# Two single-pass products in place of one full-precision product for the head statistics of the second model

**Trace summary.** The page is one execution under the profiler, slowest core; times in us unless marked ns, Lnnn a source line. Parts: engine busy times, 40 slices in busy tenths (PEclk is TensorE's granted clock), DMA queues, the critical chain, the costliest instruction groups (busy, mean ns, idle before and its releaser), DMA issues.

```text
span 1967.4 us, 26718 instructions
## 1 busy us (share of the span) xinstructions
PE 1858.3 (94%) x8662; PEld 1453.7 (74%) x8662; DVE 1106.3 (56%) x1731; ACT 877.8 (45%) x1385; POOL 874.7 (44%) x1064
## 2 busy tenths in 40 slices
PE   7999989999999999999899999998999988999988
PEld 5666667887888788888788878886776656776756
DVE  5666647712762578677567217723675553675561
ACT  6667643412432355555434213323554533554441
POOL 3323246555766333334146555754443225443323
PEclk9999989999999999999999999998999989999999
DMA  4111124433442321112144334422212212222212
GB/s 151 60 60 53 54 58 152 160 92 113 153 138 96 96 65 60 59 54 64 54 139 164 103 107 136 154 95 85 75 65 65 65 43 86 64 75 59 70 44 75
DMA packets 49228, 175.32 MB, mean 89 GB/s; under 512 B 5472, under 2 KB 5600, under 8 KB 49136
## 3 DMA queue, kind: packets, MB, share of 16 engines
q1 hardware_dynamic: 42224, 148.98, 24.1%
q10 hardware_dynamic: 6912, 25.17, 3.7%
HBM read 172.03 MB, written 2.10 MB: 89 GB/s over the span
## 4 chain that ended last, share of the span: by engine, by line
PE 77%; DVE 10%; ACT 7%; issue 5%; POOL 1%; DMA 0%; DVEq 0%; ACTq 0%; SPq 0%; POOLq 0%
PE ps_g L233 22%; PE ps_g L237 21%; PE ps_g L240 21%; PE ps_zt L946 2%; PE ps_s L1436 1%; PE ps_o L1497 1%; ACT w_hi L205 1%; PE ps_o L494 1%; PE ps_o L974 1%; DVE scr L1610 1%; PE ps_zt L484 1%; PE ps_s L385 1%; DVE scr L1132 1%; PE ps_zt L476 1%; DVE scr L442 1%
## 5 line engine op out<-in xcount | busy, mean ns | idle before, releaser
L213 POOL TENSOR_TENSOR w_lo<-raw,w_hi 128x256 fp32r<-128x256 f32 x936 | 763.8, 847 | 903.7 <-ACT w_hi L205 903.1
L205 ACT ACTIVATE w_hi<-raw 128x1024 fp32r<-128x1024 f32 x274 | 288.9, 1055 | 381.4 <-PE ps_g L240 376.0
L233 PE MATMUL ps_g<-h_hi,w_hi 128*128 128x512 f32 x1424 | 411.2, 417 | 32.6 <-ACT h_hi L294 11.5
L237 PE MATMUL ps_g<-h_lo,w_hi 128*128 128x512 f32 x1424 | 376.1, 393 | 0.6 <-DVE h_lo L266 0.6
L240 PE MATMUL ps_g<-h_hi,w_lo 128*128 128x512 f32 x1424 | 373.7, 391 | 0.3 <-DVE w_lo L221 0.3
L233 PEld LDWEIGHTS ps_g<-h_hi,w_hi 128*128 128x128 f32 x1424 | 256.1, 191 | 116.0 <-issue 52.6
L237 PEld LDWEIGHTS ps_g<-h_lo,w_hi 128*128 128x128 f32 x1424 | 269.3, 189 | 61.8 <-DVE h_lo L266 1.9
L240 PEld LDWEIGHTS ps_g<-h_hi,w_lo 128*128 128x128 f32 x1424 | 268.9, 189 | 58.0 <-DVE w_lo L221 0.7
L233 PE MATMUL ps_g<-a_hi,w_hi 128*128 128x512 f32 x768 | 204.9, 403 | 16.3 <-DVE a_lo L1644 7.5
L237 PE MATMUL ps_g<-a_lo,w_hi 128*128 128x512 f32 x768 | 198.0, 394 | 0.0
L240 PE MATMUL ps_g<-a_hi,w_lo 128*128 128x512 f32 x768 | 197.1, 392 | 0.0
(11 more groups left out here) (169 smaller groups left out, 2051.7 us busy)
## 6 DMA issues: line engine op xcount, KB each, us to landing
raw<-weights SPq DMA_DIRECT2D x274, 512.0 KB, 3.5
scr<-ada_weights ACTq DMA_DIRECT2D x48, 512.0 KB, 4.4
x<-x_tiles SPq DMA_DIRECT2D x8, 256.0 KB, 5.4
y<-x SPq DMA_DIRECT2D x8, 256.0 KB, 3.2
lvmask<-level_masks SPq DMA_DIRECT2D x1, 512.0 KB, 7.9
mats<-squares SPq DMA_DIRECT2D x1, 448.0 KB, 6.5
vecs<-vectors SPq DMA_DIRECT2D x1, 95.5 KB, 2.0
wgk<-gate_weights SPq DMA_DIRECT2D x1, 32.0 KB, 8.2
```

The source lines that it names most:

```text
L205: nc.scalar.activation(w_hi[:, t.rep % 2], raw[:, raw_slot(t)], ACT.Copy).then_inc(whi_ready, 1)
L213: ins = nc.gpsimd.tensor_tensor(w_lo[:, t.rep % 2, ks], raw[:, raw_slot(t), ks], w_hi[:, t.rep % 2, ks].bitcast(F32), ALU.subtract)
L233: nc.tensor.matmul(bank[:], w_hi[:, t.rep % 2, kk], rhs(k)[0], start=(first and n == 0), stop=False)
L237: nc.tensor.matmul(bank[:], w_hi[:, t.rep % 2, kk], rhs(k)[1], start=False, stop=False)
```

**Timings so far.**

- median time: 1975.08 us
- profiled execution, its own time: 1969.22 us
- its span in the trace: 1967.4 us
- TensorE matmul busy: 1858.3 us (94%), 8662 instructions
- VectorE busy: 1106.3 us (56%)
- ScalarE busy: 877.8 us (45%)
- GpSimd busy: 874.7 us (44%)
- chain that ended last: TensorE 77%, VectorE 10%, ScalarE 7%, issue 5%
- mean granted clock of TensorE: 0.982

**Task.**

```python
def rms_norm(x, g):
    xf = x.astype(jnp.float32)
    y = xf * lax.rsqrt(jnp.mean(xf * xf, axis=-1, keepdims=True) + EPS)
    return (y * g.astype(jnp.float32)).astype(x.dtype)

# gla_branch, 4 heads
o = jnp.einsum('bnchk,nbhkv->bnchv', q, states)
o = rms_norm(o, g_out).reshape(B, S, GLA_WIDTH)
# diff_branch, 4 heads of two maps
q = rms_norm(q.reshape(B, S, DIFF_HEADS, 2, DIFF_DH), qn_g) * (DIFF_DH ** -0.5)
k = rms_norm(k.reshape(B, S, DIFF_HEADS, 2, DIFF_DH), kn_g)
...
attn = p[:, :, 0] - lam * p[:, :, 1]
o = rms_norm(jnp.einsum('bhqk,bkhe->bqhe', attn, v), g_out) * (1.0 - lam_init)
```

**Patch.** The class `SplitUnit` makes each statistic of the second model: ScalarE squares twice, once to f32 and once to fp32r (the high part), VectorE subtracts to get the low part, and TensorE makes two products of fp32r operands into the same bank. VectorE's subtraction stands in its order of steps where ScalarE's squares stand: for q and k at `evac` 0 and 1, else at `square`. The other statistics of the kernel keep `Unit`.

```diff
+        rmats = sb("rmats", [P, 2, P], F32R)
...
+        class SplitUnit(Unit):
+
+            def __init__(self, name, mat, width, sq, rstd, hi, lo):
+                super().__init__(name, mat, width, sq, rstd)
+                self.hi, self.lo, self.lo_ready = hi, lo, sem(name + "_lo_ready")
+
+            def act_square(self, act, n, src):
+                super().act_square(act, n, src)
+                act.activation(self.hi, src, ACT.Square).then_inc(self.sq_ready, 1)
+
+            def dve_low(self, dve, n):
+                dve.wait_ge(self.sq_ready, n.of(2, 2))
+                nc.vector.tensor_tensor(self.lo, self.sq, self.hi.bitcast(F32), ALU.subtract).then_inc(self.lo_ready, 1)
+
+            def pe_stat(self, pe, n, mat=None):
+                ones = rmats[:, self.mat if mat is None else mat]
+                pe.wait_ge(self.sq_ready, n.of(2, 2))
+                if n.rep:
+                    pe.wait_ge(self.ln_done, n.v)
+                nc.tensor.matmul(ps_s[:], ones, self.hi, start=True, stop=False)
+                pe.wait_ge(self.lo_ready, n.of(1, 1))
+                nc.tensor.matmul(ps_s[:], ones, self.lo, start=False, stop=True).then_inc(self.stat_ready, 1)
...
-        b_unit = Unit("b_unit", M_HEADS, DH, bsq_b, brstd_b)
+        b_unit = SplitUnit("b_unit", M_HEADS, DH, bsq_b, brstd_b, a_lo1[:, KT - 2],
+                           a_lo1[:, KT - 1])
...
                 elif s[0] == "stat":
                     n = nth(STATS, s[1:], l)
-                    pe.wait_ge(b_unit.sq_ready, n.v + 1)
-                    if n.v:
-                        pe.wait_ge(b_unit.ln_done, n.v)
-                    nc.tensor.matmul(ps_s[:], mats[:, stat_src(s[1], it, l)[1]], bsq_b, start=True,
-                                     stop=True).then_inc(b_unit.stat_ready, 1)
+                    b_unit.pe_stat(pe, n, stat_src(s[1], it, l)[1])
...
+                elif s[0] == "evac" and it[0] == "diff" and s[1] < 2:
+                    b_unit.dve_low(dve, nth(STATS, ("qk"[s[1]], it), l))
                 elif s[0] == "evac" and (it[0] == "gla" or s[1] == 3):
...
+                elif s[0] == "square":
+                    b_unit.dve_low(dve, nth(STATS, s[1:], l))
                 elif s[0] == "stat":
...
             dve.wait_ge(mats_in_sem, 16)
+            nc.vector.tensor_copy(rmats[:], mats[:, M_ONES:M_HEADS + 1]).then_inc(rmats_ready, 1)
```

More of the change, by code:

```diff
@@ L171, in build_program @@
         h_ready = sem("h_ready")
-        matr_ready = sem("matr_ready")
+        matr_ready, rmats_ready = sem("matr_ready"), sem("rmats_ready")
         y_done = sem("y_done")
@@ L284, in norm_pe @@
             pe.wait_ge(mats_in_sem, 16)
+            pe.wait_ge(rmats_ready, 1)
             pe.wait_ge(acc_ready, KT * (n + 1))
```

**Outcome.** Run time went up by 0.95%.

| | before | after |
|---|---|---|
| median of this comparison | 1975.17 us (4 runs, 1974.81 to 1977.22) | 1994.49 us (4 runs, 1992.42 to 1996.99) |
| profiled execution, its own time | 1969.22 us | 1996.99 us |
| its span in the trace | 1967.4 us | 1995.1 us |
| chain that ended last | TensorE 77%, VectorE 10%, ScalarE 7%, issue 5% | TensorE 72%, VectorE 13%, ScalarE 8%, issue 6% |
| mean granted clock | 0.982 | 0.974 |

The change makes the kernel slower: ratio 1.0095, 95% interval 1.0083 to 1.0107, or 19.3 us.

What follows compares the result with a forecast made beforehand. TensorE's own order was taken to bound the second model, without slack where heads change. Six heads at 2.4 us gave +14 us, the other 14 statistics about -5 us: +9 us, near 1984 us; predicted 1983 us, range 1967 to 1992 us.

Steps and rivals of the forecast that it cites:

- a statistic would spare TensorE 0.4 us: Second model, TensorE: two fp32r matmuls take 0.46 us against 0.86 us in f32; 32 statistics, 13 us in all.
- the six starts of a diff head that follows another diff head: VectorE's q subtraction waits for two squares, scores 1 start 2.4 us late, TensorE about 1.9 us later after the saving.
- 0.5 us each at k: Same six heads: the k subtraction stands behind L1692, so statistic k ends near 1548.3 rather than 1547.8, 0.5 us more.
- the other 14 statistics: Statistics outside those six heads' terms: each gives 0.4 us where nothing holds it, about -5 us.
- Work added to ScalarE: Experiments' rival, no chance given: ScalarE's second square costs the time, 32 x 0.5 us.
- A like cost for every statistic: Experiments' rival, no chance given: all 32 statistics cost 0.6 us each, so restoring 8 gives 5 us, near 1990 us.
- TensorE's wait for the low part as the main cost: Experiments' rival, no chance given: with the subtraction's result unread the kernel would take 1969 to 1975 us.

**Why the prediction was wrong.**

The prediction was 1983 us, with 1967 to 1992 us as its range; 1994.5 us was measured. Slower was the right side, at more than twice the size: +19.3 us in place of +8 (the terms of the prediction sum to +9, near 1984 us).

The main cause of the outcome is the place of the new subtraction in VectorE's order of instructions. VectorE stops there until ScalarE has made both squares, 1.67 us at the q statistic of the third diff head, and the attention steps and transposes' copies behind it come late, for which TensorE then waits. Without the subtraction, all else kept, the kernel took 1969.1 us; with the subtraction in place but its result unused, 1988.0 us; with TensorE waiting for it too, 1994.5 us. With the q statistics alone put back as they were, 8 of 32, the kernel took 1978.1 us.

In what follows the statistics of one trace of the kernel after are compared with those of a second trace of the kernel before, which took 1976.7 us, near its median. A statistic "adds" what the distance from the logarithm before it to its own has grown.

- That a statistic would spare TensorE 0.4 us: right where nothing else holds TensorE. With only TensorE's side of the change in place the kernel took 1970.4 us, 5 us less than before, not the 13 us of 32 such savings. The q statistics of the last two heads gained nothing (0.00 us).
- That the second square and the subtraction would come late at the six starts of a diff head that follows another diff head, 1.9 us each after the 0.4 us saved just before, and 0.5 us each at k, 14 us in all: the mechanism is right, and so is the sum, in part by luck. The statistics of these heads, the one before each q included, add 7.3 us in each layer, 14.6 us in all. At the last two heads of each layer VectorE takes up scores 1 about as late as foretold (2.37 us at the third head, against 2.4); q adds 2.36 us and the o just before it gives 0.38 us, 1.98 us against 1.9, and k adds 0.64 us and 1.1 us. At the second head of each layer the start costs less, 1.6 us: 0.48 us at the gla statistic before, 1.1 us at q and nothing at k; the 1.1 us of k at the last head make up for it.
- The step that failed is "the other 14 statistics give 0.4 us each where nothing holds them, about -5 us". Twelve of them added 4.7 us instead; the other two, the first of each layer, can't be told from what lies before them. The fault is at the first diff head of each layer, which the prediction counted among the 14 though a subtraction for q stands there too. No scores of an earlier head run beside it, but the gla part's transposes do, and the multiplication and the copy that they wait for stand behind the q subtraction in VectorE's order. q and k of the first head together add 1.5 us in layer 1 and 3.3 us in layer 2; with the q statistics put back they give 0.4 us in each layer. The second gla statistic of the first pair adds 0.5 us in each layer. With the second square but no subtraction it adds the same 0.48 us, and with one square 0.01 us, so that part is ScalarE's. Only the gla statistic that comes first in the second pair gave its 0.4 us; the o of the last two heads gave 0.2 us in sum. 14.6 + 4.7 = 19.3 us.
- The two traces lie 20.3 us apart. Besides the 19.3 us, 1.7 us come up to the first statistic of the second model and 0.7 us between the layers, and 1.4 us are won back behind the last statistic. The two traces of the kernel before differ by 1.1 and 1.0 us at the first two of these places, so nothing is put down to the change.
- The clock was no term of the sum. At the first diff head the wait and the clock come together. These are the chains of the second trace before and of the kernel after, from the q square of layer 2 on (start us, us, what):

```profile
1776.53 0.59 ACT scr L379
...
1778.29 0.44 PE ps_zt L1451 x4
1778.73 0.92 PE ps_g L233 x4
1779.65 0.91 PE ps_g L237 x4
1780.56 0.91 PE ps_g L240 x4
```

```profile
1787.43 0.58 ACT scr L381
...
1789.82 0.61 DVE scr L444
...
1790.57 1.09 PE ps_zt L1473 x4
1791.66 1.71 PE ps_g L234 x4
1793.37 1.71 PE ps_g L238 x4
1795.07 1.00 PE ps_g L241 x4
```

From the start of the square to TensorE's transposes it takes 1.76 us before and 3.14 us after, 1.4 us more, since VectorE's copy L444 comes behind the subtraction. The transposes and twelve matmuls behind it then take 5.51 us in place of 3.18 us, 2.3 us more, at four matmuls in 1.71 us, 0.43 us each, in place of 0.23 us each: 1.2 and 2.4 GHz. The granted clock was 0.54 and 0.61 there (1788 to 1792 and 1792 to 1796 us), after TensorE had stood 2.65 us for the squares, and 1.00 in the trace before, where it had stood 2.15 us. Less the 0.4 us saved at k this is the 3.3 us. So in layer 2 the wait is the smaller part and the lower clock the larger. In layer 1 the two can't be parted so, as the second trace of the kernel before runs part of the stretch at the lower clock as well. That the subtraction is what lowered the clock is not shown: with one square and no subtraction the granted clock was 0.70 from 1772 to 1776 us at the same place, and there is one trace of each kernel but the one before. The Trainium skill, "TensorE: Matmul & The Clock Gate", in "Wait — 56ns, not 53.3ns?", gives 426.7 ns from start to start for 512 columns on the low clock and 215.7 ns on the high one; the low figure agrees with the trace (1.71 / 4 = 428 ns), the high one is measured here at 0.91 / 4 = 228 ns.

The rivals fell in this order. Work added to ScalarE: two squares or one, without a subtraction, took 1969.1 and 1970.4 us. A like cost for every statistic: putting the 8 q statistics back brought 16.4 of 19.3 us. TensorE's wait for the low part as the main cost: taken away alone it gave 6.5 us of 25.4. The subtraction on GpSimd, 1991.1 us, is less clear: it freed VectorE and cut the loss at q of the last two heads from 2.36 to 0.6 us, but it is twice as long there and TensorE waited 12.3 us for it. That is part of the 22 us between this kernel and the one without a subtraction; the rest wasn't assigned. No run left the subtraction on VectorE and moved it behind scores 1, which would test the place most directly.

**What to carry to other kernels.**

An instruction put into an in-order engine costs its wait as well as its length: 0.69 us of VectorE work had 1.67 us of standing ahead of it, and scores 1 behind it moved by both. Before adding one, look up what stands behind it and who waits for that, at every place where it will stand, also at those where the neighbours are of another kind; a saving on the busiest engine counts only where that engine isn't itself waiting. An experiment that keeps the operation but lets nobody read its result parts the cost of its place from the cost of its latency.

**What the runs showed of the hardware.**

An f32 product of 512 columns held TensorE 0.86 us and an fp32r product 0.23 us, a ratio of nearly four. The Trainium skill, "FP8 and Floating Point Precision", under "TensorE Precision Notes", has true FP32 as four passes, with which these rows agree.

Two executions of one and the same kernel before took 1969.2 and 1976.7 us. By the starts of the logarithms of the second model they part in a few steps: 1.23 us at one statistic, 1.26 and 1.25 us at two others, about 1.05 us at the first statistic of each layer, and the last one gives 1.09 us back. At the first three the granted clock was at or near its lower level for some 2 to 4 us in the second trace (0.50 from 1507 to 1509 and from 1811 to 1813 us, 0.73 from 1474 to 1478 us), and at its full level in the first. A profile can thus be 6 us from the median of its own kernel, a third of the effect here.
